# Token halves summed by TensorE in the key and value folds, a compact result tile, and six idle tiles as raw weight slots, in a decoder step on eight cores

## The diff under test

The folds of the key and value blocks are now products of `main_out` with the 128 x 64 sum of two identity halves (`pair_sum`, made once), which give the sum of the token halves at once; a key fold fills one bank, alternating, in place of two. VectorE's second pass, the tile `folded_rest` and the wait for the fold before go. Some lags change, and the first copies out of the main banks come one unit earlier. Six tiles that are idle for a time become raw slots between the key blocks and the down projection. The last unit sums the first 512 columns to their end before the second 512. The final result goes to a tile with rows of 68 tokens without gaps, and is stored by two queues in turn; before, it stood in rows of 83 (TH).

```diff
-    "mem": 0, "w_pool": 1, "cache_k": 4, "extra_0": 0, "extra_1": 8, "fold": 2,
+    "mem": 0, "w_pool": 1, "cache_k": 4, "extra_0": 2, "extra_1": 14, "fold": 2,
...
-    "fold_k": 1, "turn_sample": 3, "scores": 3, "softmax": 0, "probs": 1,
+    "fold_k": 1, "turn_sample": 5, "scores": 3, "softmax": 0, "probs": 0,
...
-ACT_LAG = {"conv": 4, "fold_out": 1, "fold_q": 1}
-DVE_LAG = {"conv": 4, "fold_out": 1, "fold_q": 1, "probs": 1, "pool_diff": 3}
+COPY_LAG = {("q", 1): 1, ("k", 0): 1, ("k", 1): 1}
+ACT_LAG = {"conv": 4, "fold_out": 1, "fold_q": 1, "fold_first_k": 1, "softmax_1": 1}
+DVE_LAG = {"conv": 4, "fold_out": 1, "fold_q": 1, "fold_first_k": 1, "softmax_1": 1, "probs_1": 1, "pool_diff": 3}
...
+LATE = RING + EXTRA * len(EXTRA_FROM)
+IDLE = (("queries", LAST["k", 7] + 8, LAST["o", 0]),
+        ("queries_by_key", LAST["k", 7] + 12, LAST["up", 7]),
+        ("cached_values_0", LAST["v", 2] + 14, LAST["up", 3]),
+        ("cached_values_1", LAST["v", 2] + 14, LAST["up", 5]),
+        ("mem_rows", FIRST["up", 0] + 3, LAST["up", 1]),
+        ("gained", FIRST["up", 0] + 18, LAST["down", 0]))
...
 def slots():
...
+        for i, (_, start, end) in enumerate(IDLE):
+            if n == start:
+                free = [LATE + i] + free
+            if n == end + 1:
+                free.remove(LATE + i)
...
+def fold_bank(block):
+    return block[1] % 2 if block[0] == "k" else 0
...
+        def store_result(eng, p):
+            eng.wait_ge(normal, PIECES * FINAL + p + 1)
+            eng.dma_start(y_t[:, piece(p), :], RESULT[:, piece(p), :]).then_inc(y_stored, 16)
...
# sync engine, before each load
+                    elif slot >= LATE:
+                        place_ = IDLE[slot - LATE][0]
+                        if place_ == "queries":
+                            sp.wait_ge(units_used, LAST["k", 7] + 1)
+                        elif place_ == "queries_by_key":
+                            sp.wait_ge(scored, 4)
+                        elif place_ == "mem_rows":
+                            sp.wait_ge(pm_split, 8)
+                        elif place_ == "gained":
+                            sp.wait_ge(normal_split, PIECES * MLP + PIECES)
+                        else:
+                            sp.wait_ge(sample_mixed, 1)
...
# VectorE, a key fold
-                            if b:
-                                dve.wait_ge(qk_split, b)
...
-                            steps.then(low(FOLDED_REST[:, :, :], folded(CH, 0), QKH[:, ks, head % 2, :]))
-                            dve.tensor_tensor(QKL[:, ks, head % 2, :], FOLDED_REST[:, :, :], folded(CH, 1), ALU.add).then_inc(qk_split, 1)
+                            low(QKL[:, ks, head % 2, :], folded(args[0], CH), QKH[:, ks, head % 2, :]).then_inc(qk_split, 1)
...
# TensorE, the last unit
+                        for c in range(wide):
+                            for kk in range(tiles):
...
+                                    ins = pe.matmul(main_bank(b, c)[0:T, 0:cols], HS[:, k, split, :], w[:, kk, cols * c:cols * c + cols],
+                                                    start=False, stop=k == total - 1 and x == 2)
+                            if c == 0:
+                                ins.then_inc(first_summed, 1)
...
# TensorE, a key or value fold
-                                ins = pe.transpose(turned(F[:, c, :], PK, P)[:, x, :], MAIN_OUT[:, c, P * (x - skip):P * (x - skip) + P], ident)
-                            ins.then_inc(filled[c], 1)
+                                ins = pe.matmul(folded(b, PK * COPIES[b])[:, PK * c + x, :], MAIN_OUT[:, c, P * (x - skip):P * (x - skip) + P], PAIR_SUM[:, :],
+                                                start=True, stop=True)
+                        ins.then_inc(filled[fold_bank(b)], 1)
```

More of the change, by code:

```diff
@@ L155 @@
 FOLDED = [b for b in BLOCKS if b[0] != "mix"]
-PAIRED = [b for b in FOLDED if b[0] != "v"]
+PAIRED = [b for b in FOLDED if b[0] not in ("k", "v")]
+def fold_bank(block):
+    return block[1] % 2 if block[0] == "k" else 0
 MIX, ATTN, MLP, FINAL = range(4)
@@ L224, in kind @@
 def kind(what, *args):
+    if what == "fold" and args[0] in (("k", 0), ("k", 1)):
+        return "fold_first_k"
+    if what in ("softmax", "probs") and args[0] == 1:
+        return f"{what}_1"
     return f"fold_{args[0][0]}" if what == "fold" else what
@@ L254, in fills @@
             block = args[0]
-            add(0, what, block, 0)
+            add(fold_bank(block), what, block, 0)
             if block in PAIRED:
@@ L336, in build @@
         MAIN_OUT = new("main_out", [P, 2, 512])
-        FOLDED_REST = new("folded_rest", [P, CH, OWN])
+        PAIR_SUM = new("pair_sum", [P, OWN])
         MEM_COLS = [new(f"mem_{n}", [P, MT]) for n in ("squares", "var", "root", "root_t", "rstd")]
@@ L361, in build @@
         HS = at("hidden", [P, FT, 2, T], F32R, mem_at)
+        RESULT = at("result", [P, KT, T], F32, mem_at)
         assert FT * 2 * T <= 2 * MT * D + 2 * KT * OWN
@@ L375, in build @@
         assert EXTRA * UNIT <= KT * 4 * OWN
+        idle_at = {"queries": norm_at, "queries_by_key": mem_at + 2 * MT * D * 4, "cached_values_0": mem_at + MT * D * 4,
+                   "cached_values_1": mem_at + MT * D * 4 + UNIT * 4, "mem_rows": mem_at + UNIT * 4, "gained": norm_at}
+        IDLE_RAW, IDLE_LOW = ([at(f"{name}_{place_}", [P, UNIT], dtype, idle_at[place_]) for place_, _, _ in IDLE]
+                              for name, dtype in (("idle_raw", F32), ("idle_low", F32R)))
         CACHE_K = at("cached_keys", [P, KT, MEM], F32, mix_at)
@@ L408, in sem @@
             return ctx.enter_context(nc.semaphore(name))
-        raw_loaded = [sem(f"raw_loaded_{s}") for s in range(RING + EXTRA * len(EXTRA_FROM))]
+        raw_loaded = [sem(f"raw_loaded_{s}") for s in range(LATE + len(IDLE))]
         mem_loaded, w_pool_loaded, cache_k_loaded, cache_v_loaded = (sem(f"{n}_loaded") for n in ("mem", "w_pool", "cache_k", "cache_v"))
@@ L432, in build @@
         x_added, kv_copied = sem("x_added"), sem("kv_copied")
+        pair_sum_made = sem("pair_sum_made")
         slice_high, slice_split, values_kept = sem("slice_high"), sem("slice_split"), sem("values_kept")
         rows_stored, kv_stored, y_stored = sem("rows_stored"), sem("kv_stored"), sem("y_stored")
-        var_ready, root_ready = sem("var_ready"), sem("root_ready")
+        var_ready, root_ready, first_summed = sem("var_ready"), sem("root_ready"), sem("first_summed")
         dve_steps = sem("dve_steps")
@@ L439, in raw @@
             slot = SLOTS[n][0]
+            if slot >= LATE:
+                return IDLE_RAW[slot - LATE][:, :]
             return RAW[:, slot, :] if slot < RING else MORE_RAW[(slot - RING) // EXTRA][:, (slot - RING) % EXTRA, :]
@@ L444, in low_of @@
             slot = SLOTS[n][0]
+            if slot >= LATE:
+                return IDLE_LOW[slot - LATE][:, :]
             return RAW_LOW[:, slot, :] if slot < RING else MORE_LOW[(slot - RING) // EXTRA][:, (slot - RING) % EXTRA, :]
@@ L460, in turned, with folded @@
             return bank[:, 0:n * t].rearrange("p (j t) -> p j t", t=t)
-        def folded(n, split):
-            return F[:, 0:n // PK, :].rearrange("p c (j a t) -> p (c j) a t", a=2, t=OWN)[:, 0:n, split, :]
+        def folded(block, n):
+            return F[:, fold_bank(block), 0:n * OWN].rearrange("p (j t) -> p j t", t=OWN)
         def main_bank(block, c):
@@ L525, in _ @@
                             sp.dma_start(to[:, e, :, :], own[row].rearrange("p (k n) -> p k n", n=HD)[:, :, cols]).then_inc(raw_loaded[slot], 16)
-                for p in range(PIECES):
-                    sp.wait_ge(normal, PIECES * FINAL + p + 1)
-                    sp.dma_start(y_t[:, piece(p), :], XG[:, piece(p), 0:T]).then_inc(y_stored, 16)
+                for p in range(0, PIECES, 2):
+                    store_result(sp, p)
                 sp.wait_ge(y_stored, 16 * PIECES)
@@ L578, in copy_out @@
                     stage, i = b
-                    act.wait_ge(units_used, LAST[b] + 1)
+                    if LAST[b] == SPLITS - 1:
+                        act.wait_ge(first_summed, 1)
+                    else:
+                        act.wait_ge(units_used, LAST[b] + 1)
                     if stage == "mix":
@@ L588, in copy_out @@
                     for c in range(COPIES[b]):
+                        if c:
+                            act.wait_ge(units_used, LAST[b] + 1)
                         act.activation(MAIN_OUT[0:rows, c, 0:cols], main_bank(b, c)[0:rows, 0:cols], ACT.Copy).then_inc(copied, 1)
@@ L634, in part @@
                                        accum_out=ROW_SUM[:, g:g + 1]).then_inc(exps, 1)
-                        if g == GROUPS - 1:
-                            load_table(ACT.Abs_reciprocal_sqrt)
                     elif what == "norm":
@@ L649, in part @@
                         act.activation(sample_tokens(0), SAMPLE_TURNED, ACT.Copy).then_inc(sample_high, 1)
+                        load_table(ACT.Abs_reciprocal_sqrt)
```

(56 more changed lines are left out.)

## The computation

```
x = x + concat(pool(h), conv(h)) @ w_out        # h = rms(x) * g, proj = h @ w_in (4096 columns)
k, v = rms(mem) @ w_k, rms(mem) @ w_v           # 256 memory rows, 4 heads of 512; outputs too
x = x + softmax(q k^T / sqrt(512)) v @ w_o      # q = rms(x) @ w_q; the sample uses cached k, v
x = x + square(relu(rms(x) @ w_up)) @ w_down    # hidden width 8192
y = rms(x)
```

## Where the time went without the edit

| what | before |
|---|---|
| measured time, median of 2 runs | 828.54 us (826.8 to 830.27) |
| profiled execution: its time, its span | 828.62 us, 826.8 us |
| TensorE matmul (PE) busy | 775.8 us (94%) |
| VectorE (DVE) busy | 651.1 us (79%) |
| ScalarE (ACT) busy | 558.4 us (68%) |
| bytes moved, mean rate | 261.91 MB, 317 GB/s |
| spans of the 8 cores | 815.8 to 826.8 us |

### Profiler output for the unedited kernel

The page is one execution under the profiler, slowest core; times in us unless marked ns, Lnnn a source line. Parts: engine busy times, 40 slices in busy tenths (PEclk is TensorE's granted clock), DMA queues, the critical chain, the costliest instruction groups (busy, mean ns, idle before and its releaser), DMA issues.

```text
span 826.8 us, 9301 instructions; the slowest of 8 cores (815.8 to 826.8 us)
## 1 busy us (share of the span) xinstructions
PE 775.8 (94%) x3562; PEld 502.2 (61%) x3562; DVE 651.1 (79%) x733; ACT 558.4 (68%) x697; POOL 6.2 (1%) x15
## 2 busy tenths in 40 slices
PE   3969999999999899999979999999999999999993
PEld 2636666669666689865645666665666555654451
DVE  6748888996878687799886987778897977787783
ACT  5565866775667677787756787667677766666671
POOL 0000000000000000000000000000000000000000
PEclk9888888998888888998978988888889999999997
DMA  8999999999899886999999999999999999999963
GB/s 264 340 346 331 340 333 343 338 307 341 269 336 338 282 254 212 313 342 344 340 335 340 338 336 344 335 342 334 342 338 338 340 334 341 342 340 328 338 241 27
DMA packets 42092, 261.91 MB, mean 317 GB/s; under 512 B 6385, under 2 KB 11121, under 8 KB 11328
## 3 DMA queue, kind: packets, MB, share of 16 engines
q1 hardware_dynamic: 41472, 258.38, 93.6%
q0 software_dynamic: 576, 2.94, 1.2%
HBM read 260.08 MB, written 1.22 MB: 316 GB/s over the span
## 4 chain that ended last, share of the span: by engine, by line
PE 70%; DMA 16%; DVE 7%; ACT 4%; issue 1%; SPq 0%; DVEq 0%; ACTq 0%
PE main L1092 62%; DMA more_raw<-weights 8%; DMA raw<-weights 8%; DVE low L748 3%; ACT high L708 2%; PE scores L1246 1%; PE side L1121 1%; PE side L1112 1%; PE scores L1011 1%; PE main L1011 1%; PE scores L1213 1%; DVE squares_summed L770 1%; PE side L1246 0%; ACT mem_turned_high L595 0%; ACT main_out L589 0%
## 5 line engine op out<-in xcount | busy, mean ns | idle before, releaser
L748 DVE TENSOR_TENSOR low<-raw,high 128x1024 fp32r<-128x1024 f32 x384 | 445.7, 1219 | 97.6 <-ACT high L708 96.6
L708 ACT ACTIVATE high<-raw 128x1024 fp32r<-128x1024 f32 x384 | 379.1, 1054 | 75.8 <-DMA raw<-weights 55.1
L1092 PE MATMUL main<-high,tokens 128*68 128x512 f32 x896 | 261.4, 417 | 3.2 <-issue 3.2
L1092 PEld LDWEIGHTS main<-high,tokens 128*68 128x68 f32 x896 | 132.0, 149 | 88.8 <-issue 4.5
L1092 PE MATMUL main<-high,hidden 128*68 128x512 f32 x512 | 140.3, 396 | 0.8 <-ACT high L708 0.7
L748 DVE TENSOR_TENSOR more_low<-more_raw,high 128x1024 fp32r<-128x1024 f32 x96 | 112.1, 1221 | 15.6 <-ACT high L708 15.5
L708 ACT ACTIVATE high<-more_raw 128x1024 fp32r<-128x1024 f32 x96 | 95.8, 1054 | 27.3 <-DMA more_raw<-weights 15.9
L1092 PE MATMUL main<-low,tokens 128*68 128x512 f32 x344 | 113.9, 414 | 0.1
L1092 PEld LDWEIGHTS main<-high,hidden 128*68 128x68 f32 x512 | 69.8, 139 | 50.9 <-ACT high L708 6.5
L1092 PEld LDWEIGHTS main<-low,tokens 128*68 128x68 f32 x344 | 50.8, 148 | 35.0 <-DVE low L748 1.4
L589 ACT ACTIVATE main_out<-main 68x512 f32<-68x512 f32 (+2 forms) x52 | 28.1, 588 | 55.8 <-PE main L1092 55.7
(11 more groups left out here) (157 smaller groups left out, 590.0 us busy)
## 6 DMA issues: line engine op xcount, KB each, us to landing
raw<-weights SPq DMA_DIRECT2D x134, 1024.0 KB, 20.1
raw<-own SPq DMA_DIRECT2D x54, 1024.0 KB, 11.1
more_raw<-weights SPq DMA_DIRECT2D x42, 1024.0 KB, 21.5
more_raw<-own SPq DMA_DIRECT2D x6, 1024.0 KB, 16.2
raw<-own SPq DMA_DIRECT2D x8, 512.0 KB, 9.1
mem_rows<-mem SPq DMA_DIRECT2D x1, 2048.0 KB, 32.9
cached_keys<-cache_k SPq DMA_DIRECT2D x1, 2048.0 KB, 22.2
cached_values<-cache_v POOLq DMA_DIRECT2D x1, 2048.0 KB, 14.9
```

The source lines that it names most:

```text
L708: act.activation(high_of(n)[:, cols], raw(n)[:, cols], ACT.Copy).then_inc(high_ready, 1)
L748: return dve.tensor_tensor(ins_out, whole, high.bitcast(F32), ALU.subtract)
L1092: ins = pe.matmul(main_bank(b, c)[0:rows, 0:cols], tokens, w[:, kk, cols * c:cols * c + cols], start=start and x == 0, stop=stop and x == ...
```

## On the chip

The kernel now needs 0.86% less time.

The changed kernel takes 822.87 us (median), the kernel before beside it 829.56 us: a ratio of 0.9914, with a 95% interval of 0.9898 to 0.9929. That lies inside the range of the forecast, with about half of the 13 us that its sum expected.

A forecast was written before the change was run, and what follows sets the result against it. The prediction took TensorE to bound the key blocks (270 to 350 us) and saturated weight transfers the stretch to 790 us. Its sum was 828.5 − 4 − 2 − 2 − 5 = 815.5 us, range 806 to 824.

The forecast's parts named there:

- The end saves 5 us: Final store: longer contiguous runs on two queues cut its 7.7 us wait to about 3.5; summing the first half earlier saves 0.6.
- The new folds cost TensorE no more than the transposes: Key and value folds: 64-column products take 125 ns against 158 for transposes, so no saving of TensorE work was counted.
- It could end slower if a fold really occupies TensorE for longer: Stretch bound by TensorE: at 268 ns per product, some 124 of them add 17 us against 13 saved, giving 832 us.
- The folds' waits return 4 us: Key blocks, 270 to 350 us: of 5.6 us TensorE idle, folds account for 4.7; about 4 us should return.
- VectorE's freed time gives 2 us: Stretch before 350 us: VectorE time freed for the splits returns 2 us more.
- the first idle slots 2 more: After the last key block: the first two idle tiles let transfers run on, saving about 2 of 2.1 us lost.
- From 350 us on the transfers are saturated: From about 350 to 790 us transfers are saturated; more slots there only hold weights longer and bring nothing.
- the three terms of the middle: Before 350 us: 4 us from fold waits, 2 from freed VectorE time, 2 from the first two idle tiles.

## Afterwards

### Why the prediction held its range and missed by half

The main cause of the measured gain is the store of the result. With the end of the change alone (result tile without gaps, two queues, order of the last unit) put into the kernel before, the ratio to the kernel before is 0.9909; the whole change measured 0.9914, and 0.9936 on a second chip, on which the end alone and every other variant named below ran. The folds, lags and slots together add nothing that these ratios show.

- *The end saves 5 us.* Right in mechanism, too small. The forecast had the last wait go from 7.7 to about 3.5 us; it went to 2.0, and from the first store to the end the mean of the cores fell from 9.5 to 3.5 us. Summing the first half first saved about half of the 0.6 us that was said: from the last unit's split to the first store it takes 11.1 us before and 10.8 after. That leaves the longer runs as the cause: the second queue did not make the gain, since with all four stores issued from one queue the ratio was 0.9939 against 0.9936, and no run had the longer runs alone. The Trainium skill, "DMA: Bandwidth & Descriptors", section Specifications, says that transfers need at least 512 B for line rate; the traces agree, with 9.5 us for runs of 272 B before and 3.5 for runs of 1,088 B after. The Trainium skill, "DMA: Bandwidth & Descriptors", section "Issuing engines are not separate DMA queues", says that issuing from several engines saves only issue time; the changed kernel with one queue agrees, with 3.7 us from the first store to the end against 3.4 with two.
- *The new folds cost TensorE no more than the transposes.* This is the step that failed. The forecast set 66 transposes in 10.4 us against eight records of 64 columns in 1.0 us, took each record for a product, and so counted no added work. Those eight records were four products: the code has two columns of tiles with two terms each. A float32 product is two records here, so a key fold grew from 8 to 16, and from 0.79 to 1.70 us at the full clock; eight of them cost about 7 us in the stretch that TensorE bounds. With the folds alone put back to transposes the kernel took 803.8 us where the changed one took 808.1; with the products in the rounded format, one record each, it took 805.4. The intervals of these two variants overlap, so whether one of them is faster is not settled.
- *It could end slower if a fold really occupies TensorE for longer.* The right danger, wrongly counted: the forecast put 0.14 us more on each of 124 operations, 17 us. The key and value folds have 78 products, 64 of them in the key folds, and at the full clock one costs 0.11 us more than a transpose: 0.9 us for each of eight folds, 7 us of work, of which 2.8 to 4.3 us show in the time. Where the rest goes is not shown.
- *The folds' waits return 4 us.* TensorE's idle time from 270 to 350 us did fall, from 5.6 to 2.75 us on the slowest cores. The longer folds filled it: on the first chip 110 MB had been moved by 352.0 us before and 352.5 after. They were level although the changed kernel's traced execution had the higher granted clock there, 0.99 against 0.92 as the mean of the cores from 262 to 330 us. On core 4, where the clock was 0.98 before and 1.00 after, the way from 80 to 110 MB took 101.3 us before and 103.8 after, so at a like clock the new middle looks slower. Why the clock differed is not shown.
- *VectorE's freed time gives 2 us, the first idle slots 2 more.* Not seen in the changed kernel. With the folds of before and all else changed, 110 MB are moved at 336.6 us against 339.9 with the end alone, so lags, earlier copies and slots may be worth some 3 us that the folds then took. But that trace of the end alone also had the lower clock (0.94 against 0.99 from 270 to 290 us), and by the ratios, 0.9884 against 0.9909, the intervals overlap. With the changed kernel's idle tiles not used as slots the ratio was 0.9928, not distinct from 0.9936. How it splits stays open.
- *From 350 us on the transfers are saturated.* Right: from 110 to 250 MB it took 412.7 us before and 412.8 after, though more raw slots were in use, and TensorE's units came 2 to 3 us later than before from the o stage to the down stage. That delay was gone by the last unit, split at 801.9 us before and 802.5 after.

The sum should thus have been 6 to 7 us at the end and nothing in the middle: the middle's gain was real as waiting and was paid back as work on the engine that bounds it. That the range held is in part luck: the three terms of the middle, 8 of the 13 us, were not seen, the end gave more than was said, and 822.87 us lies 1.1 us inside the slow end of a wide range.

### What to carry to other kernels

Price an operation by what it replaces in the same unit: count the records of one call in the trace against the calls in the code before a mean is compared, since here a float32 product left two of them and a transpose of the same tile one. Where one engine bounds a stretch, removing its waits helps only if the means adds less work to it than the waits it removes. And look at the last store on its own: here nothing was left to overlap with it, and the length of its contiguous runs decided what it cost.

### What the runs showed of the hardware that was not expected

- Half the columns bought nothing: on core 4, at a granted clock of 1.00, 16 records of 64 columns took 1.70 us, 106 ns each, and eight transposes of 128 columns 0.79 us, 99 ns each, all with a stationary tile of 128 x 128.
- The same product in the rounded format is one record: eight took 0.82 us, also at 1.00.
- 68 x 2048 floats stored from the tile with gaps took 9.5 us from the first issue to the end, as the mean of the cores, and 3.5 us from the tile without them, at the same bytes.
